# Two hybrid blocks on one core: order of rows, low part and high parts where the second mixer opens, and a finer wait in its output unit

### What is the reference?

```python
def hybrid_mixer(xn, w_in, ret_g, hgrn_g, w_out, lb):
    proj = xn @ w_in                       # 1024 -> nine groups of 512 columns
    rq, rk, rv, rg, hq, hf_fwd, hf_bwd, hi, hg = jnp.split(proj, splits, axis=-1)
    ...                                    # retention over rq, rk, rv; HGRN2 over hq, hf, hi, both directions
    r_out = from_heads(rms_normalize(r_out)) * ret_g * jax.nn.silu(rg)
    h_out = rms_norm(from_heads(h_out), hgrn_g) * jax.nn.silu(hg)
    return jnp.concatenate([r_out, h_out], axis=-1) @ w_out

for layer in range(2):
    h = h + hybrid_mixer(rms_norm(h, norm1_g[layer]), ...)
    h = h + expert_choice_ffn(rms_norm(h, norm2_g[layer]), ...)   # 16 experts, 32 rows each
```

### Which lines change?

Three edits. VectorE makes the rows of both tiles before the low part of the second unit's weights. x's high parts in the second mixer are made by ScalarE, in four copies behind the high part of the second unit, each announced by a new semaphore `full_hi`; VectorE waits for them and makes the low parts as before. The first output unit of both layers starts when the first pair of merged rows is there and asks for the second pair ahead of its third chunk.

```diff
@@ ScalarE, start of the mixer
                 if l:
                     high_part(u + 1)
+                    for i in range(NT):
+                        for half in range(2):
+                            c = slice(4 * half, 4 * half + 4)
+                            act.wait_ge(full_ready, 2 * i + half + 1)
+                            s.activation(xT_r[:, c, i * P:(i + 1) * P], xs[:].rearrange("p i (c s) -> p c i s", c=DC)[:, c, i, :],
+                                         ACT.Copy).then_inc(full_hi, 1)
                 high_part(u + 2)
@@ VectorE, end of the first layer's experts
                     for i in range(NT):
                         dve.wait_ge(x_ready, 8 + 2 * i)
                         normalise(i)
-                        if i:
-                            low_part(FIRST2[1] + 1)
                         for half in range(2):
                             ...
                             tt(rows_of(c, i), WB[2 * i + half][:].rearrange("p (c s) -> p c s", c=4),
                                vc("n1_1")[:, c].unsqueeze(2).to_broadcast([P, 4, P]), ALU.mult).then_inc(full_ready, 1)
+                    low_part(FIRST2[1] + 1)
                     dve.wait_ge(full_ready, 4)
                     for i in range(NT):
                         for half in range(2):
                             c = slice(4 * half, 4 * half + 4)
-                            hi = xT_r[:, c, i * P:(i + 1) * P]
-                            own.link(v.tensor_copy(hi, rows_of(c, i)))
-                            tt(x_lo2[:, c, i, :], rows_of(c, i), hi.bitcast(F32), ALU.subtract).then_inc(xT_ready, 1)
+                            dve.wait_ge(full_hi, 2 * i + half + 1)
+                            tt(x_lo2[:, c, i, :], rows_of(c, i), xT_r[:, c, i * P:(i + 1) * P].bitcast(F32),
+                               ALU.subtract).then_inc(xT_ready, 1)
@@ TensorE, rows_unit
-            def rows_unit(u, act_T, first, last_unit, slots=(), late=(), tiles=(0, 1)):
+            def rows_unit(u, act_T, first, last_unit, slots=(), late=(), tiles=(0, 1), halfway=None):
                         for k in range(4):
+                            if k == 2 and at + n == 0 and halfway:
+                                halfway()
@@ TensorE, output units, both layers
                 for n in range(2):
-                    pe.wait_ge(gm_sb, 4 * l + 2 * (n + 1))
+                    pe.wait_ge(gm_sb, 4 * l + 2 * n + 1)
                     ...
-                              [[], [], [], [first_logits]] if n else (), (0, 1) if n else (1, 0))
+                              [[], [], [], [first_logits]] if n else (), (0, 1) if n else (1, 0),
+                              lambda: pe.wait_ge(gm_sb, 4 * l + 2 * (n + 1)))
```

More of the change, by code:

```diff
@@ L474, in build @@
         full_ready = sem("full_ready")
+        full_hi = sem("full_hi")
         xt_ps = sem("xt_ps")
```

### What does the profiler show before the change?

One profiled execution on the slowest core, in us unless ns is written; L12 is line 12 of the kernel. 1 busy time (PEld: TensorE's weight loads), 2 busy tenths in 40 slices (PEclk: granted clock), 3 DMA queues, 4 the chain that ended last, 5 costly groups with the idle time before them and its releaser, 6 DMA issues.

```text
span 1676.5 us, 28206 instructions
## 1 busy us (share of the span) xinstructions
PE 1318.9 (79%) x12512; PEld 918.4 (55%) x12512; DVE 552.2 (33%) x812; ACT 444.4 (27%) x575; POOL 124.9 (7%) x152
## 2 busy tenths in 40 slices
PE   7999999999999986666566666999987656566564
PEld 5688877998889843323222223788843323222232
DVE  7764676355575520000000001485520000000001
ACT  4326645443564311101001011455211101001011
POOL 0130000000304000000000000304000000000000
PEclk9999999999999999888989888999989888989888
DMA  9134343464444799999999999334799999999997
GB/s 332 36 117 147 143 149 139 172 221 155 151 151 178 308 401 424 426 427 424 428 424 427 427 426 406 120 142 185 310 389 424 426 427 425 428 425 428 426 425 309
DMA packets 87071, 516.56 MB, mean 308 GB/s; under 512 B 6480, under 2 KB 6608, under 8 KB 54480
## 3 DMA queue, kind: packets, MB, share of 16 engines
q1 hardware_dynamic: 83488, 509.20, 74.9%
q0 software_dynamic: 992, 3.42, 0.5%
q10 hardware_dynamic: 2512, 2.75, 0.5%
HBM read 514.30 MB, written 1.05 MB: 307 GB/s over the span
## 4 chain that ended last, share of the span: by engine, by line
DMA 45%; PE 43%; DVE 7%; issue 2%; ACT 2%; SPq 1%; DVEq 0%; ACTq 0%
DMA board<-in_w_down 14%; DMA board<-in_w_gate 12%; PE dense L1605 8%; PE dense L1607 8%; PE dense L1606 8%; DMA ring<-in_w_gate 7%; DMA ring<-in_w_up 5%; PE bank L2153 4%; DMA board<-in_w_up 4%; DMA ring<-in_w_in 2%; PE dense L1622 2%; PE bank L2180 2%; DVE board L1413 1%; PE dense L1658 1%; DMA ring<-in_even_w_in 1%
## 5 line engine op out<-in xcount | busy, mean ns | idle before, releaser
L2153 PE MATMUL bank<-ring,board 128*32 128x256 f32 x2624 | 198.9, 457 | 149.3 <-DMA ring<-in_w_up 87.9
L2153 PEld LDWEIGHTS bank<-ring,board 128*32 128x32 f32 x2624 | 91.9, 126 | 247.6 <-DMA ring<-in_w_up 105.9
L1250 DVE TENSOR_TENSOR ring_parts<-ring,ring_parts 128x4096 fp32r<-128x4096 f32 (+1 forms) x42 | 175.4, 4179 | 116.3 <-ACT ring_parts L853 116.2
L1037 ACT ACTIVATE board<-bank 128x256 f32<-128x256 f32 x32 | 12.3, 385 | 746.1 <-PE bank L2153 746.1
L1520 DVE TENSOR_TENSOR board<-board,bank 128x256 f32<-128x256 f32 x32 | 13.5, 421 | 569.3 <-ACT board L1037 569.3
L853 ACT ACTIVATE ring_parts<-ring 128x4096 fp32r<-128x4096 f32 (+1 forms) x46 | 157.9, 3436 | 101.7 <-DMA ring<-in_w_in 41.6
L2153 PE MATMUL bank<-board 128*32 128x256 f32 x1472 | 115.6, 472 | 69.9 <-DMA board<-in_w_up 44.9
L1605 PE MATMUL dense<-board_parts,ring_parts 128*128 128x256 f32 x528 | 152.2, 288 | 0.0
L1607 PE MATMUL dense<-board_parts,ring_parts 128*128 128x256 f32 x528 | 149.4, 283 | 0.0
L1605 PE MATMUL dense<-ring_parts,board_parts 128*128 128x512 f32 x320 | 128.6, 402 | 2.2 <-DVE board_parts L1453 2.2
L2153 PEld LDWEIGHTS bank<-board 128*32 128x32 f32 x1472 | 52.3, 131 | 132.5 <-DMA board<-in_w_up 57.2
(11 more groups left out here) (338 smaller groups left out, 2025.5 us busy)
## 6 DMA issues: line engine op xcount, KB each, us to landing
ring<-in_w_gate SPq DMA_DIRECT2D x42, 2048.0 KB, 41.1
ring<-in_w_down SPq DMA_DIRECT2D x42, 2048.0 KB, 41.0
ring<-in_w_up SPq DMA_DIRECT2D x40, 2048.0 KB, 40.9
board<-in_w_up SPq DMA_DIRECT2D x24, 2048.0 KB, 40.1
board<-in_w_gate SPq DMA_DIRECT2D x22, 2048.0 KB, 40.7
board<-in_w_down SPq DMA_DIRECT2D x20, 2048.0 KB, 40.6
ring<-in_w_in SPq DMA_DIRECT2D x18, 2048.0 KB, 7.9
ring<-in_even_w_in SPq DMA_DIRECT2D x10, 2048.0 KB, 9.2
```

Source lines behind the costliest of these rows:

```text
L1250: tt(lo, slot_of(u), hi.bitcast(F32), ALU.subtract).then_inc(lo_done, 1)
L2153: last = mm(WB[0][32 * q:32 * q + 32, 256 * (j % 2):256 * (j % 2) + 256], xeT[:, 4 * (j // 2) + k, :], w[:, k * D + 256 * q:k * D + 256 * ...
```

### How long did it take before?

| what | value |
|---|---|
| median of three runs | 1677.45 us |
| the profiled execution, its time | 1678.38 us |
| the profiled execution, its span in the trace | 1676.5 us |
| TensorE busy | 1318.9 us (79%) |
| VectorE busy | 552.2 us (33%) |
| ScalarE busy | 444.4 us (27%) |
| mean granted TensorE clock | 0.931 |
| chain that ended last | DMA 45%, PE 43%, DVE 7% |

### Faster or slower?

New time over old: 0.9971, so close to no change.

The changed kernel takes 1671.9 us (median of eight runs, 1669.42 to 1674.85); in the same comparison the kernel before takes 1676.78 us (eight runs, 1674.22 to 1679.15). The ratio is 0.9971, with a 95% interval of 0.9962 to 0.9981: 4.9 us gained (3.2 to 6.4). The forecast was 1672.7 us.

A forecast was written before the change was run, and what follows sets the result against it. The prediction took TensorE to set the pace at both changed places. It summed 3.0 + 1.6 + 0.2 = 4.8 us, about 4.7 after semaphores, to 1672.7 us, range 1669.8 to 1675.8.

The forecast's parts named there:

- The size of the wait and of the slow stretch: Second mixer's opening: TensorE's 3.03 us idle before tile 1 goes; 1.6 us of the 4.83 us at clock 0.66 returns.
- neither the low part nor x's low parts become a wait: Second mixer's opening: low part ready about 1054.1, x's low parts about 1057; TensorE asks for them at about 1058.8 us.
- ScalarE's copies are free: Second mixer's opening: four copies of about 0.5 us each fall into ScalarE's 2.44 us wait for a transfer.
- the output unit's finer wait gives almost nothing: First output unit, both layers: starts up to 1.10 us sooner, then needs the last mix rows; about 0.1 us per layer kept.
- the gain reaches the end: Everything behind the opening, including ring slots for experts' weights, hangs on TensorE's units, so about 4.7 us reaches the end.
- The counter-forecast: Last 450 us: experts' weight stream starts no earlier, takes the whole gain back; about 1677.3 us; within 0.2% given 0.24.
- The sum of 4.7 us: Whole kernel: 3.0 idle, 1.6 clock and 0.2 output units make 4.8 us, about 4.7 after a little for semaphores.

### Why was the prediction right?

**The main cause.** The gain of 4.9 us (ratio 0.9971, 0.9962 to 0.9981) comes, as far as the runs can tell, from one thing: in the second mixer's first unit TensorE no longer stands between tile 0 and tile 1, because VectorE makes tile 1's rows before the 4.42 us low part of the next unit's weights. With only this order changed the kernel gained 3.2 us (1.5 to 4.9); with the order put back and all else of the change kept it gained nothing, ratio 1.0003 (0.9994 to 1.0013). The 3.2 us are less than 4.9, but their interval reaches it.

**The size of the wait and of the slow stretch.** Forecast were 3.03 us of idle and an estimated 1.6 us from the clock. In the trace before, the last 24 float32 matmul instructions of that unit (12 products) and the wait between them took 14.81 us up to the next unit's first product; in all four traces with the new order they took 9.90 or 9.91 us. That is 4.91 us against the forecast 4.6. With three products that nobody reads put into the gap of the old kernel, so that the wait stayed and only the idleness went, it took 13.18 us: 1.63 us are the clock's share and 3.28 us the wait's. The 0.25 us more than the idle of 3.03 us fit the end of the group ahead of it: eight instructions take 3.60 us when a group ends with them, where a third of the 9.90 us is 3.30.

The granted clock was 0.66 on average in the 4.8 us behind the idle and 1.00 with the gap filled. The Trainium skill, "TensorE: Matmul & The Clock Gate", Part 1, has it that the default state is throttled and that activity releases the throttle, with 1.2 and 2.4 GHz as the two levels. By that rule, the traces agree: the same products at the same place run slow behind an idle engine and fast behind a busy one.

**That neither the low part nor x's low parts become a wait.** Right. They end 2.1 us ahead of their use. With VectorE also making the high parts, as it did before, they still came 0.25 us ahead. In these two traces ScalarE's copies buy margin; without the new order they gave nothing. Whether they add something to the order in the times stays open, as the intervals of 0.9981 (0.9971 to 0.9991) without them and 0.9963 (0.9949 to 0.9977) with them overlap.

**That ScalarE's copies are free.** Right: four of them took 2.17 us, 0.54 each against the 0.5 estimated. They used up most of the idle time before the next high part, whose wait for its transfer went from 2.44 to 0.22 us; that high part's low part began with no idle on VectorE and long before TensorE wanted it.

**That the output unit's finer wait gives almost nothing.** Right, and the forecast 0.1 us per layer was still too much. The 1.10 us of idle ahead of the unit came back as 1.28 us ahead of the transposes in it, where TensorE waits for mix rows that VectorE makes only after another 4.4 us low part. From the transposes ahead of the unit to the add of the last half of x it took 31.21 us before and 31.20 after in the second mixer, 31.20 and 31.24 in the first. The wait alone gave 0.9996 (0.9986 to 1.0006). With the opening as changed and the output unit as before 6.2 us were gained (3.9 to 8.6), so nothing of the gain hangs on it. With the mix rows moved ahead of the low part the stage took 29.73 us, so the named cause, the low part ahead of the mix rows, is shown; the trace shows it twice, once in each layer, in one execution.

**That the gain reaches the end.** Right. The stretch between the opening and the output unit took 121.39 us before and 121.40 after, and the stretch behind it with the expert stream 460.55 and 458.81 us. The counter-forecast, that the weight stream would not start earlier and take the gain back, would have shown as a last stretch some 4.9 us longer. It doesn't: in all eight traces, of both orders, it lies between 458.55 and 460.57 us.

**What the forecast missed.** It treated the opening, from the adds to x to the second unit, as a fixed 25.86 us. The wait's length depends on how fast TensorE ran tile 0: the rows of tile 1 come at a time set by VectorE's low part, so a slow tile 0 runs into the wait. One execution with the old order (and the rest of the change) had a first half of tile 0 of 5.63 us instead of 4.28, a low part that began 0.39 us sooner, a wait of only 1.29 us, no fall of the clock behind it, and 23.85 us in all. The new order took 22.05 and 21.97 us with a slow tile 0 and 20.90 and 21.03 with a faster one. So, estimated from these single traces, the change is worth about 1.8 us in an execution of the one kind and 5.0 in one of the other. The sum of 4.7 us was worked out from a trace of the second kind; how often each kind comes, no run shows. That the centre of the times, 4.9 us with an interval of 3.2 to 6.4, lies so near the sum is therefore partly luck. Two readings of the old trace were also 0.1 us early, without effect: the transposes for tile 1's rows end at 1048.71 us and not 1048.6, and TensorE reaches those in the output unit at 1195.41 us and not 1195.3.

### What carries over to other kernels?

Where one engine makes both what the next step waits for and a long piece that is due later, put the short piece first; the low part of 4.42 us here ended 9.4 us ahead of its use in the old order, and the rows were waited for. Count with a wait on TensorE what the clock takes behind it: here 1.6 us on top of 3.3. And before splitting a wait, look for the next thing that the engine asks for: a finer wait of 1.1 us was worth nothing until the rows behind it came earlier too.

### What did the runs show of the hardware?

**Which of VectorE and GpSimd gets ahead where they meet goes with 2.3 us.** In the second mixer GpSimd's first rotary product meets VectorE's chain of products. In six of eight traces it was held up; this is the changed kernel, GpSimd and then VectorE:

```profile
1134.54 4.20 POOL L705 TENSOR_TENSOR row<-board,con 128x256 f32<-128x256 f32 x1 [57.80 <-ACT board L774]
1138.71 1.71 POOL L706 TENSOR_TENSOR row<-board,con 128x256 f32<-128x256 f32 x1
```

```profile
1134.57 1.22 DVE L1411 TENSOR_TENSOR board<-board 128x1024 f32<-128x1024 f32 x1
1135.69 1.23 DVE L1260 TENSOR_TENSOR ring_parts<-ring,ring_parts 128x1024 fp32r<-128x1024 f32 x1
1136.83 1.22 DVE L1420 TENSOR_TENSOR board<-board 128x1024 f32<-128x1024 f32 x1
```

In two it was not, one of them the kernel with the opening as changed and the output unit as before:

```profile
1134.64 0.72 POOL L705 TENSOR_TENSOR row<-board,con 128x256 f32<-128x256 f32 x1 [57.76 <-ACT board L774]
1135.32 1.72 POOL L706 TENSOR_TENSOR row<-board,con 128x256 f32<-128x256 f32 x1
```

```profile
1134.70 1.75 DVE L1411 TENSOR_TENSOR board<-board 128x1024 f32<-128x1024 f32 x1
1136.37 1.76 DVE L1260 TENSOR_TENSOR ring_parts<-ring,ring_parts 128x1024 fp32r<-128x1024 f32 x1
1138.05 1.75 DVE L1420 TENSOR_TENSOR board<-board 128x1024 f32<-128x1024 f32 x1
```

GpSimd's first product takes 0.72 us instead of 4.20, and VectorE's three take 1.75 instead of 1.22. (In the six, VectorE's later products slow down too, to between 1.57 and 1.76 us, once GpSimd's first one has ended.) The stretch from the second unit to the transposes ahead of the output unit took 123.70 and 123.68 us in these two traces and 121.35 to 121.40 in the six others. TensorE's waits for VectorE's products in that stretch come to 2.5 and 2.6 us in the two, and to 0.3 to 0.5 in the six, which accounts for the difference. The Trainium skill, "SBUF — State Buffer", "Who interferes with whom", says: "Issue order, not op shape, decides who blocks." On the shape the traces agree, as the same GpSimd product was held up in six traces and not in two. On the order they settle nothing: GpSimd's record starts first in all eight, 0.03 to 0.05 us ahead of VectorE's in the six and 0.06 in the two.

**TensorE's clock behind idle times of different length.** Behind 3.03 and 2.68 us of idle at this place tile 1 ran slowly (the 16 instructions up to the next unit took 8.18 and 8.27 us, at a mean granted clock of 0.66 and 0.65 in the first 4.83 us), behind 1.29 and 0.43 us it didn't (6.57 us in both).
